# Attention steps made of several pieces of query columns in a decoder block on eight cores

## The edit

Steps become lists of pieces. A piece is what a step was: a key block and the query columns that see it, with a column offset in the step's buffers. Pieces under 512 columns are packed into bins of up to 512; own and other bins are joined where they fit. The order in a group is: full pieces, the first diagonal block (own, other), then the bins. Steps go from 530 to 400: 80 to 68 in each of the four widest heads, then 72 to 54, 56 to 35, 44 to 23 and 38 to 16. Every piece keeps its products, its exponential segments and its mask.

```diff
+def fill(pieces):
+    bins = []
+    for x in sorted(pieces, key=lambda x: x[2] - x[3]):
+        for b in bins:
+            if sum(y[3] - y[2] for y in b) + x[3] - x[2] <= 512:
+                b.append(x)
+                break
+        else:
+            bins.append([x])
+    return bins
 def head_steps(h):
     W = WINDOW[h]
     steps = []
     for G in range(4):
         s0 = 4 * G
+        narrow = [[], []]
+        wide, masked = [], []
         for j in range(max(0, s0 - (W - 1)), s0 + 4):
...
             for which in range(2):
-                steps.append((G, j, which, (lo - s0) * 128, (hi - s0 + 1) * 128, j - s0 if j >= s0 else -1))
+                x = (j, which, (lo - s0) * 128, (hi - s0 + 1) * 128, j - s0 if j >= s0 else -1)
+                if hi - lo < 3:
+                    narrow[which].append(x)
+                elif j == s0:
+                    masked.append([x])
+                else:
+                    wide.append([x])
+        own, oth = fill(narrow[0]), fill(narrow[1])
+        both = []
+        for b in list(own):
+            for c in list(oth):
+                if sum(x[3] - x[2] for x in b + c) <= 512:
+                    own.remove(b)
+                    oth.remove(c)
+                    both.append(b + c)
+                    break
+        for b in wide + masked + own + both + oth:
+            pieces, off = [], 0
+            for x in b:
+                pieces.append(x + (off,))
+                off += x[3] - x[2]
+            steps.append((G, pieces))
     return steps
...
-        PVS = [sum(1 for _, s in STEPS[:n] if s[5] < 0 or s[2] or s[4] - s[3] > 128) for n in range(NSTEPS + 1)]
+        WORK = [[(n - 1, x, 0) for x in (masked_pieces(STEPS[n - 1][1]) if n else [])] +
+                [(n, x, k) for x, k in open_blocks(STEPS[n][1])] for n in range(NSTEPS)]
...
+                for j, which, c0, c1, i_d, off in pieces:
+                    bi = NOWN * which + j
+                    for m in range(2):
+                        S = bank(2 * (n % 2) + m)
+                        mm = e.matmul(S[:, off:off + c1 - c0], lhsT=KT[p % 2][64 * m:64 * m + 64, bi * 128:(bi + 1) * 128],
+                                      rhs=QT[p % 2][64 * m:64 * m + 64, G * 512 + c0:G * 512 + c1], start=True,
+                                      stop=True)
+                mm.then_inc(s_qk, 1)
...
+                for src, piece, k in WORK[n]:
+                    if src < n:
+                        e.wait_ge(s_mask, MASKED[n])
+                    elif not waited:
+                        e.wait_ge(s_exp, n + 1)
+                        waited = True
+                    mm = pv_block(src, piece, k)
+                mm.then_inc(s_pv, 1)
...
-                e.wait_ge(s_pv, PVS[n + 1])
+                e.wait_ge(s_pv, n + 1)
```

More of the change, by code:

```diff
@@ L71, in segments, with masked_pieces, open_blocks @@
 def segments(h, step):
-    G, j, which, c0, c1, i_d = step
+    G, pieces = step
     g = GRAIN[h]
[L76 to L79, removed]
     out = []
[L81 to L84, removed]
-    return out
+    for j, which, c0, c1, i_d, off in pieces:
+        cuts = {c0, c1} | set(range(c0 - c0 % g + g, c1, g))
+        if which and i_d >= 0:
+            cuts |= {min(c0 + 128, c1)}
+        cuts = sorted(cuts)
+        for a, b in zip(cuts, cuts[1:]):
+            block = 4 * G + -(-b // g) * g // 128 - 1
+            kind = 2 if which and i_d >= 0 and a < c0 + 128 else which
+            out.append((off + a - c0, off + b - c0, bias_column(h, kind, block - j)))
+    return out
+def masked_pieces(step):
+    return [x for x in step[1] if not x[1] and x[4] >= 0]
+def open_blocks(step):
+    return [(x, k) for x in step[1] for k in range((x[3] - x[2]) // 128) if k or x[1] or x[4] < 0]
 def quanta_of(p):
@@ L92, in quanta_of @@
     total = 8 * NZ if p + 1 == NH else NQUANTA
-    pe = [0.67 * (s[4] - s[3]) / 512 for s in steps]
+    pe = [0.67 * sum(x[3] - x[2] for x in s[1]) / 512 for s in steps]
     act = [sum(0.18 + 0.00167 * (b - a) for a, b, _ in segments(HEADS[p], s)) for s in steps]
@@ L332, in build_nc @@
         NSTEPS = len(STEPS)
-        MASKED = [sum(1 for _, s in STEPS[:n] if s[5] >= 0 and not s[2]) for n in range(NSTEPS + 1)]
-        PVS = [sum(1 for _, s in STEPS[:n] if s[5] < 0 or s[2] or s[4] - s[3] > 128) for n in range(NSTEPS + 1)]
+        MASKED = [sum(len(masked_pieces(s)) for _, s in STEPS[:n]) for n in range(NSTEPS + 1)]
+        WORK = [[(n - 1, x, 0) for x in (masked_pieces(STEPS[n - 1][1]) if n else [])] +
+                [(n, x, k) for x, k in open_blocks(STEPS[n][1])] for n in range(NSTEPS)]
         def group_of(n):
@@ L343, in build_nc @@
         LAST_IN = {}
-        for n, (p, (G, j, which, c0, c1, i_d)) in enumerate(STEPS):
-            for i in range(c0 // 128, c1 // 128):
+        for n, work in enumerate(WORK):
+            for src, (j, which, c0, c1, i_d, off), k in work:
                 for m in range(2):
-                    ob = (2 * i + m) // 3
-                    LAST_IN[4 * p + G, ob] = n
+                    LAST_IN[group_of(src), (2 * (c0 // 128 + k) + m) // 3] = n
         USE = psum_uses()
@@ L471, in pool_program @@
             step_weights = 0
-            for n, (p, (G, j, which, c0, c1, i_d)) in enumerate(STEPS):
+            for n, (p, step) in enumerate(STEPS):
                 if n == FIRST[p] and p == 5:
@@ L483, in pool_program @@
                     pair_weights(p // 2 + 1)
-                if i_d >= 0 and not which:
+                for j, which, c0, c1, i_d, off in masked_pieces(step):
                     e.wait_ge(s_exp, n + 1)
-                    blk = P[n % NP][:, :, c0:c0 + 128]
+                    blk = P[n % NP][:, :, off:off + 128]
                     e.tensor_tensor(out=blk, in0=blk, in1=trim[:, :].unsqueeze(1).to_broadcast([128, 2, 128]),
                                     op=ALU.mult).then_inc(s_mask, 1)
-                if p == NH - 1 and step_weights < 8 and not which:
+                if p == NH - 1 and step_weights < 8:
                     if step_weights == 0:
@@ L558, in qk @@
             def qk(n):
-                p, (G, j, which, c0, c1, i_d) = STEPS[n]
-                bi = NOWN * which + j
+                p, (G, pieces) = STEPS[n]
                 if n == 0:
@@ L567, in qk, with pv_block @@
                     e.wait_ge(s_exp, n - 1)
[L568 to L571, removed]
+                for j, which, c0, c1, i_d, off in pieces:
+                    bi = NOWN * which + j
[4 more added lines that the diff above has]
+                                      stop=True)
                 mm.then_inc(s_qk, 1)
             begun = set()
-            def pv_block(n, i):
-                p, (G, j, which, c0, c1, i_d) = STEPS[n]
-                g = 4 * p + G
+            def pv_block(n, piece, k):
+                p = STEPS[n][0]
+                j, which, c0, c1, i_d, off = piece
+                g = group_of(n)
                 for m in range(2):
-                    reg, ob = oreg(i, m)
+                    reg, ob = oreg(c0 // 128 + k, m)
                     first = (g, ob) not in begun
@@ L585, in pv_block @@
                         e.wait_ge(s_oc[ob], g)
-                    mm = e.matmul(reg, lhsT=P[n % NP][:, m, i * 128:(i + 1) * 128], rhs=V[p % 2][:, NOWN * which + j, :],
+                    a = off + k * 128
+                    mm = e.matmul(reg, lhsT=P[n % NP][:, m, a:a + 128], rhs=V[p % 2][:, NOWN * which + j, :],
                                   start=first, stop=False, skip_group_check=True)
@@ L596, in pv @@
                     e.wait_ge(s_pev, evicted(p, 19))
[L598 to L607, removed]
+                waited = False
+                for src, piece, k in WORK[n]:
[6 more added lines that the diff above has]
+                mm.then_inc(s_pv, 1)
             e.wait_ge(s_const, 16)
@@ L777, in act_program @@
                 if n >= NP:
-                    e.wait_ge(s_pv, PVS[n - NP + 2])
+                    e.wait_ge(s_pv, n - NP + 2)
                 S = psall[:, (n % 2) * 1024:(n % 2 + 1) * 1024].rearrange("p (m n) -> p m n", m=2)
```

## The program it belongs to

```python
h = rms_norm(x, norm_g[l])
proj = jnp.einsum('bsd,dc->bsc', h, w_in[l])
q, k, v, z_a, u, vb, z_b, g_a, g_b = jnp.split(proj, split_idx, axis=-1)
# causal differential attention with ALiBi; 8 heads, two maps of 64, values of 128, 4096 positions
s = jnp.einsum('bqhmd,bkhmd->bhmqk', qi, k) * scale
s = s - slopes[None, :, None, None, None] * dist_i
s = jnp.where(causal, s, NEG_INF)
p = jax.nn.softmax(s, axis=-1)
a = p[:, :, 0] - lam * p[:, :, 1]
o = jnp.einsum('bhqk,bkhe->bqhe', a, v)
o = rms_norm(o, subln_g[l], SUBLN_EPS) * (1.0 - lam_init)
y_a = o.reshape(B, S, WIDTH_A) * jax.nn.silu(z_a)
y_b = spatial_gating(gelu(u), gelu(vb), ln_b_g[l], ln_b_b[l], w_s[l], b_s[l]) * silu(z_b)
merged = sigmoid(g_a) * (y_a @ w_a[l]) + sigmoid(g_b) * (y_b @ w_b[l])
x = x + merged @ w_out[l]
return rms_norm(x, final_g)
```

## The kernel as it stood

| | |
|---|---|
| Time, median of 3 | 1319.61 us (1319.48 to 1321.27) |
| Profiled execution, its time | 1312.59 us |
| Its span, slowest core | 1311.6 us |
| TensorE busy | 1212.5 us, 92% |
| ScalarE busy | 712.2 us, 54% |
| VectorE busy | 570.2 us, 43% |
| GpSimd busy | 136.8 us, 10% |
| Exponentials, L782 | 696 in 499.6 us |
| Score products, L570 | 1060 in 179.1 us |
| Value products, L586 | 3192 in 271.4 us |
| TensorE busy from 180 to 840 us | 613.91 of 660 us |

### Its profile

How to read it: one execution, slowest core, us unless ns; L and a number is a source line. 1 busy time by engine, 2 the same in 40 slices (tenths; PEclk the granted TensorE clock), 3 DMA queues, 4 the chain that set the end, 5 groups by cost and what they waited for, 6 DMA issues and landing times.

```text
span 1311.6 us, 27245 instructions; the slowest of 8 cores (1306.5 to 1311.6 us)
## 1 busy us (share of the span) xinstructions
PE 1212.5 (92%) x9765; PEld 679.5 (52%) x9886; DVE 570.2 (43%) x1050; ACT 712.2 (54%) x1131; POOL 136.8 (10%) x186
## 2 busy tenths in 40 slices
PE   3688999999999999999898988999999999999997
PEld 2374575575566566466474554444555444444443
DVE  5674224324233332433435467961357411233367
ACT  5767787777777777677565555353333211111144
POOL 1001001002001002102111141010000001101000
PEclk9799999999999999999999999999999999999999
DMA  9943000004000001202000064243254305265024
GB/s 217 307 111 39 1 2 1 1 2 50 1 2 2 1 1 21 30 1 24 11 2 1 1 81 50 33 48 49 33 137 58 49 1 65 75 118 65 1 83 175
DMA packets 66273, 64.10 MB, mean 49 GB/s; under 512 B 2912, under 2 KB 55520, under 8 KB 66144
## 3 DMA queue, kind: packets, MB, share of 16 engines
q0 software_dynamic: 52000, 26.22, 17.6%
q1 hardware_dynamic: 14144, 36.12, 8.7%
HBM read 80.16 MB, written 8.39 MB: 68 GB/s over the span
## 4 chain that ended last, share of the span: by engine, by line
PE 82%; ACT 5%; DVE 5%; issue 5%; DMA 2%; POOL 1%; DVEq 0%; ACTq 0%; SPq 0%; POOLq 0%
PE psall L644 28%; PE psall L586 13%; PE psall L547 13%; PE psall L553 9%; PE psall L570 9%; ACT sb_P L782 5%; PE psall L712 4%; PE psall L661 3%; DMA sb_xt<-x 2%; PE psall L533 1%; PE psall L509 1%; DVE sb_KT L894 1%; PE psall L677 1%; PE psall L687 1%; DVE sb_fo L904 1%
## 5 line engine op out<-in xcount | busy, mean ns | idle before, releaser
L782 ACT ACTIVATE sb_P<-psall,sb_bias 128x256 bf16<-128x256 f32 (+3 forms) x696 | 499.6, 748 | 206.2 <-PE psall L570 202.1
L586 PE MATMUL psall<-sb_V,sb_P 128*128 128x130 bf16 x3192 | 271.4, 220 | 35.6 <-ACT sb_P L782 23.7
L644 PE MATMUL psall<-sb_hT_own,sb_wh 128*128 128x512 bf16 x1177 | 276.2, 379 | 1.5
L586 PEld LDWEIGHTS psall<-sb_V,sb_P 128*128 128x128 bf16 x3192 | 206.4, 98 | 116.6 <-issue 71.8
L644 PEld LDWEIGHTS psall<-sb_hT_own,sb_wh 128*128 128x128 bf16 x1208 | 116.2, 98 | 131.4
L570 PE MATMUL psall<-sb_QT,sb_KT 64*128 64x512 bf16 (+3 forms) x1060 | 179.1, 335 | 2.8 <-issue 1.0
L814 ACT ACTIVATE sb_tA<-psall 128x512 bf16<-128x512 f32 x96 | 57.3, 597 | 219.4 <-PE psall L644 218.0
L487 POOL TENSOR_TENSOR sb_P<-sb_P,sb_trim 128x256 bf16<-128x256 bf16 x128 | 89.3, 697 | 604.6 <-ACT sb_P L782 604.5
L547 PE MATMUL psall<-sb_hT_own,sb_wqkv 128*128 128x512 bf16 x468 | 141.4, 399 | 9.6 <-DVE sb_KT L894 4.8
L897 DVE CAST sb_V<-psall 128x512 bf16<-128x512 f32 x58 | 40.1, 692 | 161.5 <-PE psall L553 161.5
L570 PEld LDWEIGHTS psall<-sb_QT,sb_KT 64*128 64x128 bf16 x1060 | 50.8, 93 | 90.0 <-issue 46.9
(11 more groups left out here) (125 smaller groups left out, 1003.2 us busy)
## 6 DMA issues: line engine op xcount, KB each, us to landing
sb_xt<-x SPq DMA_DIRECT2D x32, 512.0 KB, 14.6
sb_wh<-w_in POOLq DMA_DIRECT2D x24, 512.0 KB, 11.4
sb_wqkv<-w_in POOLq DMA_DIRECT2D x14, 512.0 KB, 14.8
sb_o_n<-x SPq DMA_DIRECT2D x8, 512.0 KB, 10.7
sb_YA<-x SPq DMA_DIRECT2D x8, 512.0 KB, 12.0
out<-sb_o_n SPq DMA_DIRECT2D x16, 256.0 KB, 2.1
out<-sb_YA SPq DMA_DIRECT2D x16, 256.0 KB, 2.2
sb_wh<-w_a POOLq DMA_DIRECT2D x4, 512.0 KB, 10.2
```

The costliest lines, as they stand in the source:

```text
L586: mm = e.matmul(reg, lhsT=P[n % NP][:, m, i * 128:(i + 1) * 128], rhs=V[p % 2][:, NOWN * which + j, :], start=first, stop=False, skip_grou ...
L644: mm = e.matmul(bank(b), lhsT=wt[:, dc, c4 * 128:(c4 + 1) * 128], rhs=srcT[:, dc, tg * 512:(tg + 1) * 512], start=(dc == 0), stop=(dc == 7))
L782: ex = e.activation(out=P[n % NP][:, :, a:b], in_=S[:, :, a:b], func=AF.Exp, scale=0.125, bias=bias[:, col:col + 1])
```

## Measured

Slower: a run takes 0.9% more time than it did.

The changed kernel takes 1332.01 us (median of 4, 1331.16 to 1333.46), against 1320.11 us of the kernel before beside it: ratio 1.009, 95% interval 1.0078 to 1.0102. It is slower by about 12 us, 0.9%, and lies 2 us above the range. In later measurements some executions, whatever the kernel, took about 100 us or more longer, with the cores of one die at a lower granted clock; all times given here leave these out.

The account below looks back on a forecast made before the run. The prediction took TensorE to set the time through attention, with ScalarE having slack on average. Its terms, -14 - 8 + 16 + 2 = -4 us, led to 1315 us, range 1302 to 1330.

Parts of the forecast that it names:

- the last term of the sum: Two narrowest heads: finalizing pieces run just ahead of the copies and two masks follow one another, adding 2 us.
- The term for closing three banks together: End of each group: three accumulator copies in the last step, 0.5 us of new wait on 32 groups, 16 us.
- The gain in score products: Score products in attention: 130 fewer hand-overs, each saving a fixed part of about 0.11 us, give back about 14 us.
- The 8 us from shorter waits for exponentials: Narrow stretches of attention: fewer hand-overs shorten TensorE's waits for exponentials, taking 8 us off 23.7 us.
- The forecast of the other side: Group ends and merged steps: copies cost 1 us per group, pieces still pay their fixed part; kernel near 1330 us.

## Afterwards

### Why the prediction was wrong

The prediction, 1315 us, was a sum of four terms on the time before: 14 us back for 130 hand-overs fewer, 8 us back from waits for exponentials, 16 us lost by closing three accumulator banks in one step, and 2 us lost in the two narrowest heads, where finalizing pieces run ahead of the copies and masks follow one another.

The main cause of the loss: in the heads of windows 3 and 2 a group has only four to six steps left, VectorE does one finalizing piece after a step and runs all that are still due of seven ahead of the accumulator copies, and TensorE can't begin the next group's value products without these copies. It stood up to 4.5 us at the end of a group, 35.0 us over all heads where it had been 3.3, and got half its clock in stretches around these waits. With nothing changed but two pieces after each step in place of one, the kernel went from 0.9% slower than the kernel before to 1.3% faster (1295.4 against 1312.4 us beside it). Those 2.2% are about 28 us. On core 2, 23.5 us of it lie in the two narrowest heads (127.2 to 103.7 us) and 3.8 us in the head of window 9 (92.9 to 89.1). Of the 23.5 us, 14 are shorter waits for copies (22.2 to 8.2 us there); that the rest comes from the clock is likely and was not measured by itself.

- **The step that failed is the last term of the sum: 2 us for the pieces ahead of the copies and the paired masks.** The mechanism was named, its size was not worked out; it measured 23.5 us in these two heads. Four pieces took 3.7 us at the end of a group, and TensorE had only the next scores (0.4 us) to hide them with. TensorE's own waits for masks fell from 2.7 to 1.1 us; beside masks two of the four pieces ran 0.3 us longer than elsewhere. The two heads became 16.6 us longer on core 2 (110.6 to 127.2), as what merging gains there was smaller than this; put back to their old steps alone they take 110.5 us again and the whole kernel 1307 to 1308 us, below the 1313 us of the kernel before beside it.
- **The clock was not in the sum.** From 700 to 850 us the granted clock of the slowest core is 0.90, where the kernel before had 0.97 and 1.00 from 700 to 800; that is 15 us not granted. Five projection products behind a wait of 4.5 us took 0.47 us each, six ahead of it 0.24 each. On core 2, from 690 to 870 us, 15.4 us of clock were not granted in the changed kernel, and 1.7 us with two pieces a step.
- **The term for closing three banks together, 0.5 us a group and 16 us in all, had the right size in the kernel before.** With its copies held back to the end of the group that kernel became 16 us slower. It isn't spread evenly: heads of windows 16 and 9 pay 2.6 to 3.8 us each, windows 3 and 2 nothing together. A likely reason is that in the narrowest head the copies were not spread before either, as the prediction took them to be: the recorded 1.37 us is three copies in a row, right behind a finalizing piece. In the changed kernel the term was not measured alone; with two pieces a step 12.6 us more waiting for copies stay than before the change. The second head shows how the gain is used up there: 12 steps fewer are worth about 1.3 us at 0.11 us each, and its waits on core 2 grew by 1.6 us for copies (0.5 to 2.1) and 1.0 us for exponentials (3.2 to 4.2).
- **The gain in score products, 14 us, is borne out.** The fixed part of a pair is paid once a step, as assumed: six products of a merged step hold TensorE 0.32 us, as a single pair of 512 columns did. Their busy time fell by more, 21.7 us (179.1 to 157.4), but busy time also counts what overlaps with the next instruction: a pair of 512 columns is busy 0.39 us and holds TensorE 0.32. By the same two rows 130 pairs fewer are 23 us of busy time and 14 us of TensorE's time.
- **The 8 us from shorter waits for exponentials did not come.** They are 22.5 us where they were 23.7, and 25.1 us in the kernel with two pieces a step.
- **The forecast of the other side**, near 1330 us, had a wrong mechanism: copies at 1 us a group and a fixed part paid by each piece. With these (32 us lost in place of 16, nothing back for hand-overs) its own terms add up to 26 us more, about 1346 us and not 1330. That it ended near the time measured is chance.

The slowest core adds something that attention does not explain. Behind attention core 2 takes 2.3 us longer than before; a wait on VectorE's statistics there went from 1.3 to 5.5 us. Cores 4 to 7 of the profiled execution, the slowest among them, also have five to seven stretches at a granted clock of 0.81 there and take 5 to 8 us longer than the others; no profile of another kernel here shows such stretches. In its four executions the slowest of cores 0 to 3 took 1323.7 to 1325.5 us. Where this comes from was not tried, and whether the kernel before had it when it took 1320 us beside the changed one is not recorded; in its profiled execution, 1312.6 us, it had not. So how much of the 12 us it makes up stays open by some microseconds; core 2 alone became 8 us longer (1309.6 to 1317.7).

### What to carry to other kernels

Work that an engine does "one piece after each step" has a rate, and a change that lowers the number of steps changes that rate: count the pieces against the steps of the shortest group, and look at what stands behind those left over. On an engine that runs in order, put what others wait for ahead of what nobody waits for, but see what else is queued behind it: moving the heap behind the copies won 17.9 us in the two narrow heads but held up evictions in wider ones (one wait of 2.2 us in each of two heads looked at), which became 1.7 to 4.2 us longer, while spreading it over the steps won 23.5 us in the narrow heads and made the wide ones no longer, the first apart. A term whose mechanism is named should be sized from the rows and not rounded in: with four steps in a group three of seven pieces are done before its last step, four are left, and at 0.7 us each they are near 3 us at each group end.

### What the runs showed of the hardware that was not expected

The cost of a wait of TensorE can go beyond the wait: 22 us of waits for copies in the two narrow heads came with 15 us of clock not granted in the same stretch. Which wait brings the half clock was not isolated. In the kernel before with its copies held back, waits of up to 1.5 us, 22.8 us in all, came with a granted clock of 1.00 on core 2 from 650 to 870 us; in the changed kernel with two pieces a step, products right behind a wait of 1.49 us ran at half the clock (0.45 us each).

VectorE's pieces stretched beside GpSimd's masks: the addition and the squaring took 1.05 and 0.97 us during four masks that took 3.43 us together, 0.86 each, while both pieces take 0.69 us and a mask about 0.65 us where they don't overlap (in the changed kernel with two pieces a step); the sum along rows, which has one tensor to read, kept its 0.69 us within the same masks. The Trainium skill, page "SBUF — State Buffer", section "SBUF: two separate sides", says that an operation of VectorE with two SBUF inputs and one of GpSimd that reads SBUF lock a shared pair of ports, each for its whole instruction. By that rule just the two pieces with two inputs should wait; the trace agrees.

Four pieces ahead of a copy delayed it by their full length, though nothing in the copy needs them. The Trainium skill, page "PSUM — Partial Sum Buffer", section "Engine vs sequencer instructions", says that VectorE's queue is strictly first in, first out; the trace agrees, as the value products they wait for were done by 786.0 us, and the copies began at 790.10 us, 0.17 us behind the last piece.
